# First convolution tap as a scaled copy on ScalarE, token rows stored in five groups

## The edit

ScalarE makes tap 0 as a copy with a scale for each partition, after the evictions of the chunk, and VectorE begins with tap 1. The store of the token rows is cut into five, each issued after its copy and with a semaphore of its own, and each copy of the next chunk waits for the store of its own group only.

```diff
-        d_tokb = sem2("d_tokb")
+        d_tokb = [sem2("d_tokb%d" % gi) for gi in range(5)]
...
                 if cc < 12:
-                    sp.wait_ge(s_ctk, 5 * cc + 5)
-                    sp.dma_start(out=tok_s[cc], in_=tokb[:, :, :]).then_inc(d_tokb, 16)
+                    for gi in range(5):
+                        g8 = slice(8 * gi, min(8 * gi + 8, NTA))
+                        sp.wait_ge(s_ctk, 5 * cc + gi + 1)
+                        sp.dma_start(out=tok_s[cc][:, g8, :], in_=tokb[:, g8, :]).then_inc(d_tokb[gi], 16)
...
                 if tb == 0 and cc >= 2:
-                    act.wait_ge(s_tap, 5 * (cc - 1))
+                    act.wait_ge(s_tap, 4 * (cc - 1))
...
-                if gi == 0 and cc >= 1:
-                    act.wait_ge(d_tokb, 16 * cc)
+                if cc >= 1:
+                    act.wait_ge(d_tokb[gi], 16 * cc)
...
+            def first_tap(cc):
+                act.wait_ge(s_cev, 9 * cc + 9)
+                act.activation(out=acc[cc % 2][:, :], in_=pre[cc % 2][:, 0:CL], func=AF.Copy, scale=cpar[:, cc, 0:1]).then_inc(s_tap0, 1)
...
             for cc in range(2):
                 for tb in range(9):
                     evict(cc, tb)
+                first_tap(cc)
             for cc in range(16):
                 qb = post[cc % 2]
-                act.wait_ge(s_tap, 5 * cc + 5)
+                act.wait_ge(s_tap, 4 * cc + 4)
...
                         evict(cc + 2, tb)
                         if cc < 12 and 2 <= tb < 7:
                             tok(cc, tb - 2)
+                    act.wait_ge(s_silu2, 2 * cc + 2)
+                    first_tap(cc + 2)
...
-                dve.wait_ge(s_cev, 9 * cc + 9)
-                if cc >= 2:
-                    dve.wait_ge(s_silu2, 2 * (cc - 1))
-                dve.tensor_scalar(out=ab[:, :], in0=pb[:, 0:CL], scalar1=cpar[:, cc, 0:1], scalar2=None, op0=ALU.mult).then_inc(s_tap, 1)
+                dve.wait_ge(s_tap0, cc + 1)
                 for tap in range(1, 5):
-                    dve.wait_ge(s_tap, 5 * cc + tap)
+                    if tap > 1:
+                        dve.wait_ge(s_tap, 4 * cc + tap - 1)
                     dve.scalar_tensor_tensor(out=ab[:, :], in0=pb[:, tap:tap + CL], scalar=cpar[:, cc, tap:tap + 1], in1=ab[:, :],
                                              op0=ALU.mult, op1=ALU.add).then_inc(s_tap, 1)
```

More of the change, by code:

```diff
@@ L623, in build @@
         d_post = [sem("d_post%d" % i) for i in range(2)]
-        d_tokb = sem2("d_tokb")
+        d_tokb = [sem2("d_tokb%d" % gi) for gi in range(5)]
         d_cast = [sem("d_cast%d" % i) for i in range(4)]
-        s_pre0, s_cmm, s_cev, s_tap, s_silu2 = sem2("s_pre0"), sem2("s_cmm"), sem2("s_cev"), sem2("s_tap"), sem2("s_silu2")
+        s_tap0, s_pre0, s_cmm, s_cev, s_tap, s_silu2 = sem2("s_tap0"), sem2("s_pre0"), sem2("s_cmm"), sem2("s_cev"), sem2("s_tap"), sem2("s_silu2")
         s_ctr, s_ctk, s_dtm, s_dtv, s_dta = sem2("s_ctr"), sem2("s_ctk"), sem2("s_dtm"), sem2("s_dtv"), sem2("s_dta")
@@ L662, in conv_sp @@
             sp.wait_ge(d_ut, 16)
-            sp.wait_ge(d_tokb, 16 * 12)
+            for gi in range(5):
+                sp.wait_ge(d_tokb[gi], 16 * 12)
             sp.wait_ge(d_post[0], 64)
```

## The program it belongs to

```python
def depthwise_conv(u, w):
    return lax.conv_general_dilated(u, w[:, None, :], window_strides=(1,), padding='SAME',
                                    dimension_numbers=('NWC', 'WIO', 'NWC'),
                                    feature_group_count=u.shape[-1])

def ssd_mixer(z, xbc, dt_raw, h0_f, h0_b, conv_w, conv_b, dt_bias, a_log, d_skip, norm_w):
    b, l = xbc.shape[0], xbc.shape[1]
    xbc = jax.nn.silu(depthwise_conv(xbc, conv_w) + conv_b)
    xs, bm, cm = jnp.split(xbc, [D_SSD, D_SSD + SSD_GROUPS * SSD_STATE], axis=-1)
    ...
    dt = jax.nn.softplus(dt_raw.reshape(b, l, 2, SSD_HEADS) + dt_bias)
    da = dt * -jnp.exp(a_log)
    ...

def reference(...):
    ...
    prj_c = modulate(rmsnorm(ctx, norm1[layer]), sh1c, sc1c) @ w_in[layer]
    prj_l = modulate(rmsnorm(x, norm1[layer]), sh1, sc1) @ w_in[layer]
    ...
```

## The kernel as it stood

| what | us |
|---|---|
| three timed runs, median (lowest to highest) | 2862.6 (2855.87 to 2924.4) |
| the profiled execution, time | 2831.92 |
| the profiled execution, span of the slowest core | 2830.3 |
| spans of the eight cores | 2746.6 to 2830.3 |
| busy in the span: PE | 1980.5 |
| busy: VectorE (DVE) | 1404.4 |
| busy: ScalarE (ACT) | 1180.0 |
| busy: GpSimd (POOL) | 1040.3 |
| L802, taps 1 to 4 on VectorE, x64 | 304.3 |
| share of the chain that ended last: DMA tok_s<-sb_tokb | 3% |
| share of that chain: DVE sb_acc L802 | 2% |

### One profiled run, no edit

One profiled execution on the slowest core, in us unless ns is written; L12 is line 12 of the kernel. 1 busy time (PEld: TensorE's weight loads), 2 busy tenths in 40 slices (PEclk: granted clock), 3 DMA queues, 4 the chain that ended last, 5 costly groups with the idle time before them and its releaser, 6 DMA issues.

```text
span 2830.3 us, 38556 instructions; the slowest of 8 cores (2746.6 to 2830.3 us)
## 1 busy us (share of the span) xinstructions
PE 1980.5 (70%) x11654; PEld 1037.8 (37%) x11654; DVE 1404.4 (50%) x1603; ACT 1180.0 (42%) x1988; POOL 1040.3 (37%) x762
## 2 busy tenths in 40 slices
PE   6878788669936677774899896165788788889100
PEld 1454444223424344442555553122343344444000
DVE  1548899861154678781434444711232233333467
ACT  2725676411136788882566563011122222222122
POOL 1610010000265566662555552142454455554000
PEclk9998999889968899996999998577998899999655
DMA  9969979688569767659777785889999977775898
GB/s 285 307 163 178 132 142 168 138 139 238 192 172 226 196 164 200 180 134 256 204 204 233 191 214 97 189 196 234 232 253 240 226 164 175 173 234 129 250 374 355
DMA packets 220579, 578.61 MB, mean 204 GB/s; under 512 B 38744, under 2 KB 117080, under 8 KB 198624
## 3 DMA queue, kind: packets, MB, share of 16 engines
q0 software_dynamic: 68800, 242.40, 42.7%
q1 hardware_dynamic: 151584, 333.76, 37.4%
HBM read 801.25 MB, written 226.76 MB: 363 GB/s over the span
## 4 chain that ended last, share of the span: by engine, by line
PE 37%; DMA 20%; DVE 14%; issue 13%; ACT 7%; another core or an unknown queue 5%; POOL 2%; SPq 2%; DVEq 1%; ACTq 0%; POOLq 0%
PE ps_bank L1948 8%; DMA sb_Wgu<-wgu,sb_widx 5%; DMA out<-sb_of 5%; PE ps_bank L698 4%; PE ps_bank L1539 4%; DMA tok_s<-sb_tokb 3%; PE ps_bank L1967 3%; DVE sb_mt L1412 3%; DVE sb_acc L802 2%; PE ps_bank L914 2%; PE ps_bank L916 2%; DMA sb_bq<-tok_s 2%; PE ps_bank L1248 1%; DVE sb_yz L1667 1%
## 5 line engine op out<-in xcount | busy, mean ns | idle before, releaser
L1948 PE MATMUL ps_bank<-sb_Wgu,sb_hTx 128*128 128x512 bf16 x1536 | 382.0, 406 | 60.9 <-DMA sb_Wgu<-wgu,sb_widx 56.1
L802 DVE SCALAR_TENSOR_TENSOR sb_acc<-sb_pre,sb_cpar,sb_acc 128x4356 f32<-128x4356 bf16 x64 | 304.3, 4755 | 6.7
L698 PE MATMUL ps_bank<-sb_uT,sb_wcb 128*128 128x512 bf16 (+1 forms) x1152 | 262.9, 385 | 8.2 <-ACT sb_pre L747 6.8
L2022 DVE TENSOR_TENSOR sb_actb<-ps_bank,sb_sgb 128x512 bf16<-128x512 f32 x96 | 66.4, 692 | 375.1 <-PE ps_bank L1948 224.6
L1948 PEld LDWEIGHTS ps_bank<-sb_Wgu,sb_hTx 128*128 128x128 bf16 x1536 | 153.4, 103 | 253.2 <-issue 114.1
L1967 PE MATMUL ps_bank<-sb_Wd,sb_actT 128*128 128x512 bf16 x768 | 189.6, 392 | 13.0 <-DMA sb_Wd<-w_ed,sb_widx 11.2
L2013 DVE TENSOR_TENSOR sb_yblk<-ps_bank,sb_g 128x512 f32<-128x512 f32 x192 | 123.5, 685 | 145.2 <-remote 70.1
L1412 DVE TENSOR_TENSOR sb_mt<-ps_bank,sb_eb 128x1024 bf16<-128x1024 f32 x128 | 156.1, 1220 | 61.0 <-ACT sb_eb L1343 55.2
L1866 POOL DMA_INDIRECT sb_Wgu<-wgu,sb_widx x96 | 101.2, 1054 | 222.5 <-PE ps_bank L1948 104.4
L1986 ACT COPY sb_hTx<-ps_bank 128x512 bf16<-128x512 bf16 x96 | 56.1, 585 | 287.6 <-PE ps_bank L1937 188.7
L698 PEld LDWEIGHTS ps_bank<-sb_uT,sb_wcb 128*128 128x128 bf16 x1152 | 114.7, 102 | 127.6 <-issue 29.0
(11 more groups left out here) (280 smaller groups left out, 4121.1 us busy)
## 6 DMA issues: line engine op xcount, KB each, us to landing
sb_xt<-x SPq DMA_DIRECT2D x64, 512.0 KB, 9.4
wgu<-w_eg POOLq DMA_DIRECT2D x32, 1024.0 KB, 33.8
wgu<-w_eu POOLq DMA_DIRECT2D x32, 1024.0 KB, 11.3
sb_wmh<-w_mod SPq DMA_DIRECT2D x16, 1024.0 KB, 15.9
sb_tabs<-dft_tab SPq DMA_DIRECT2D x4, 4096.0 KB, 24.2
sb_xq<-tok_s SPq DMA_DIRECT2D x16, 1024.0 KB, 7.8
y_s<-sb_yout SPq DMA_DIRECT2D x32, 512.0 KB, 4.4
sb_yt<-y_s SPq DMA_DIRECT2D x32, 512.0 KB, 7.9
```

The lines of the kernel that those rows point to most:

```text
L698: mm = pe.matmul(psA[g % 4][:, 0:n], lhsT=wb[:, kc, j * 128:(j + 1) * 128], rhs=uT[:, kc, tok0:tok0 + n], start=(kc == 0), stop=(kc == KC ...
L802: dve.scalar_tensor_tensor(out=ab[:, :], in0=pb[:, tap:tap + CL], scalar=cpar[:, cc, tap:tap + 1], in1=ab[:, :], op0=ALU.mult, op1=ALU.add ...
L1948: mm = pe.matmul(dst[:, :], lhsT=hTb[t % 2][:, kc, :], rhs=Wgu[t % NSTR][:, off + kc * 512:off + (kc + 1) * 512], start=(kc == 0), stop=(k ...
```

## A guess before measuring

VectorE was taken to set the convolution stage's pace at 21.6 us a chunk, ScalarE close behind at 20.8 us. Terms of +25, -10, about +10 and about -20 us gave +5 us: 2867 us, range 2835 to 2900 us.

## Timing with the edit

The edit cost 1.4% of the run time.

The changed kernel is slower by 1.35%: the ratio to the kernel before is 1.0135, with a 95% interval of 1.0097 to 1.0173. The medians of 20 runs each are 2877.85 us and 2834.73 us. The profiled execution of the changed kernel took 2858.61 us. (The ratio leaves out the slow runs, most of them with a lower clock on one die; the medians do not.)

The account below looks back on a forecast made before the run.

Parts of the forecast that it names:

- who would set the pace: Convolution stage: VectorE sets the pace at 21.6 us a chunk before, ScalarE close behind with a serial 20.8 us.
- the turnaround: ScalarE, SiLU to SiLU in the eight chunks with exponentials: 24.7 us with the tap, against 21.6 us before, +25 us.
- the four other chunks: Convolution chunks with token rows but no exponentials: 21.4 us each with the tap on ScalarE, no change.
- the start and the end: Convolution stage: about +10 us from first taps ahead of chunk 0's work; last four chunks at VectorE's new pace, -10 us.
- the stores: Token-row stores of the convolution stage: five with a semaphore each start earlier, are waited for later, about -20 us.
- The slower case: Longer ScalarE turnaround holds back TensorE and stores still block: twelve chunks +5 us each, near 2925 us; 0.04 for over 2% slower.

## Review

### Why the prediction held in its range and failed in its sum

The forecast was 2867 us, +5 us, and within 2%. The time measured is 2877.85 us against 2834.73 us, and the ratio 1.0135 (1.0097 to 1.0173): within 2%, inside the stated range of 2835 to 2900 us, and slower, but by some 38 us (1.35% of 2834.73 us) and not by 5 us. That the time lies inside the range is in part luck. The forecast started from 2862.6 us, the median of three runs, 28 us above the median of twenty; 1.0135 times 2862.6 us would be 2901 us, just outside.

**The main cause.** The first tap stands in ScalarE's serial turnaround, from one SiLU to the next. With the tap moved alone, and the store left as it was, the convolution stage took 436.1 us in place of 404.0 us (means of eight cores), and the mean span rose by 32.4 us; the whole change raised it by 36.2 us. The turnaround went from 20.8 us in an undisturbed chunk to 27.1 us in chunks with exponentials, while VectorE's pace was 21.6 us a chunk before. VectorE, relieved of 41.6 us of work, then waited 134.7 us for ScalarE's first tap.

**Right: who would set the pace.** The forecast said that VectorE's gain would be lost because ScalarE was only a microsecond behind it and its work is serial. The tap was estimated at 3.9 us on ScalarE and took 3.93 us.

**Mis-sized: the turnaround.** It was put at 24.7 us (20.8 + 3.9) and measured 27.1 us. Nearly all of the missing 2.4 us is TensorE's clock. TensorE cannot transpose before the SiLU is done, its pause grew from about 3 to 6.98 us, and behind it the granted clock was 0.54 of full speed for 5.2 us, mostly the lower level of 1.2 GHz: one block of eight matmuls took 3.62 us and the next 1.89 us. With added matmuls in the pause the clock stayed up and the turnaround was 24.8 to 25.3 us on all cores, close to the forecast's figure. Of the 96 pauses ahead of a chunk's transposes (twelve chunks, eight cores) 28 were followed by the low clock in the kernel before, and 93 in the changed kernel. With its own pause filled the stage of the kernel before was 11 us shorter, but how much of that is the clock is not shown.

**Mis-sized: the four other chunks.** They were forecast at 21.4 us, no change. (The first of them is counted with the start, below.) In chunk 1 SiLU followed SiLU after 23.4 us, where it was 21.1 us before (means of eight cores). In chunk 10, which has token rows and no exponentials, it did so after 24.0 us, where it was 19.8 to 20.1 us before. The same low clock is in it: with TensorE's pause filled it took 21.4 to 21.5 us.

**Right: the start and the end.** The first turnaround rose from 24.2 to 29.3 us on core 3, and the first SiLU came 5.9 us later, in a stage that began 1.6 us later: 9.5 us in all, forecast at about 10 us. The last three turnarounds fell from about 22.0 to 19.7 us: 7 us less, forecast at 10 us for four chunks.

**The step that failed: the stores.** Cut into five, with an earlier issue and a later wait, they were to give back 20 us. Alone in the kernel before they lengthened the stage by 9 us, with a ratio of 1.0007 (0.9952 to 1.0062): in the eight chunks with exponentials they gained 11 us, and in the last chunk with token rows they lost 17 us; beside the moved tap they lengthened it by 14 us (436.1 to 450.4 us), of which the mean span shows 4 us. The idle time that they were to remove was real, but the argument looked at when a store is issued and not at its rows. The single store has 128 rows of 8704 bytes, the five have 640 rows, of 2048 and 512 bytes. While weight casts ran, the two DMA queues moved the same number of packets, 402 and 402 in 26 us, but 2.93 MB and 0.73 MB. So the stores of chunk 10 landed one group every nine or ten microseconds, and the chunk behind them took 42.6 to 46.8 us, where it took 26.3 to 30.8 us with the tap moved and a single store. With three of the casts moved out of the stage it took 23.9 us. Issuing the five together, with all the waits in one place, made it 53.7 to 57.3 us, so the waits one after another are not the reason.

**Missed as well: who else would heal the stores.** With the tap moved and a single store the store wait fell from 46.2 to 11.7 us by itself, as the longer turnaround leaves the store more time. The forecast credited that gain to the cut. The eight chunks with exponentials show it: they took 194.6 us before, 217.8 us with the tap alone and 217.3 us with both, so beside the moved tap the cut gained nothing there.

**The slower case.** The forecast had one in which the longer turnaround also holds back TensorE and the stores still block, at 5 us more in each of twelve chunks and a time near 2925 us, with a chance of 0.04 for over 2%. Both of its conditions came true: TensorE lost its clock, and the last chunk with token rows waited for stores. The twelve chunks with token rows took 4 us more each in the mean of the eight cores, and the time grew by 38 us, so that case described the mechanism better than the forecast did.

**Left open.** The stage lost 46 us and the span 36 us; the experts' stage ran shorter by the difference, and no run isolates why. What the first tap alone does to the time of the slowest core is read from the spans of one execution, not from a timed ratio.

### What to carry to other kernels

Before work is moved from the pacing engine to the next one, follow the receiving engine's serial chain through one period, and count what the engines that wait for it lose: here 3.9 us of work became 6.3 us of turnaround, because TensorE's longer pause also cost it its clock for some microseconds. Cutting a transfer so that it can start earlier also cuts its rows; look at the packet counts of the queues that run beside it, since the same bytes in five times as many packets can land much later. If a wait for a transfer is to be removed, measure first whether the rest of the change has removed it already.

### What the runs showed of the hardware that was not expected

- Two DMA queues with work for the same engines moved the same number of packets, though the rows of one had 8192 bytes and those of the other 2048: 402 and 402 packets (2.93 and 0.73 MB) in 26 us of the changed kernel, 376 and 375 in the kernel with its stores issued together.
- Twenty-eight added matmuls, 6.21 us of useless work on TensorE, made each chunk 2.3 us faster by keeping the clock up. In the kernel before, with twelve of them a chunk, the stage was 11 us shorter in the mean of one execution.
- Pauses of TensorE of mostly about 3 us (2.9 to 5.6 us) were followed by the lower clock in 20 of 64 cases in the kernel before, pauses of 6.7 to 7.4 us in 64 of 64 in the changed kernel.
- ScalarE's scaled copy of 4356 columns from bf16 to f32 took 3.93 us, its SiLU of 4096 columns 3.69 us: 0.90 ns a column for either, 1.5 times VectorE's 2.60 us for the same tap.
